# Splitting the FFN's input weights and tokens into high and low fp32r halves, with three products for each one before

## What was changed

The tokens after the layer norm are split once: ScalarE rounds them to fp32r (`h_hi`), VectorE subtracts this from them (`h_lo`). The input weights of tile f + 2 are split in the same way in four quarters while tile f is worked on, the high halves into four rotating buffers and the low ones over the loaded weights. For every tile but the first, each f32 product of `up` becomes three fp32r products: high by high, high by low, low by high. The `down` products stay f32. The split of tile 1 is made just after the attention.

```diff
+        F_HI = [M_LA, M_LA + 8 * D, M_WOWN, M_WOWN + 8 * D]
+        f_hi = [at(f"f_hi{j}", [P, 2, KC, P], o, F32R) for j, o in enumerate(F_HI)]
+        f_lo = [at(f"f_lo{s}", [P, 2, KC, P], M_HTOK + 12288 * s, F32R) for s in F_SLOTS]
+        h_hi = at("h_hi", [P, KC, OWN], M_LN, F32R)
+        h_lo = at("h_lo", [P, KC, OWN], M_LN + 4 * KC * OWN, F32R)
...
+        def quarter_of(tile, quarter):
+            return tile[:, quarter // 2, 4 * (quarter % 2):4 * (quarter % 2) + 4, :]
+
+        def act_f_high(act, f, quarters):
+
+            for q in quarters:
+                if q == 0:
+                    act.wait_ge(f_loaded[f % len(F_SLOTS)], 16 + 32 * (f // len(F_SLOTS) + 1))
+                    if f <= 2:
+                        act.wait_ge(S["score_done"], NT)
+                    elif f <= 4:
+                        act.wait_ge(S["mix_done"], 3)
+                    else:
+                        act.wait_ge(S["f_done"], 2 * (f - 4) + 2)
+                nc.scalar.activation(quarter_of(f_hi[(f - 1) % 4], q), quarter_of(f_in[f % len(F_SLOTS)], q), ACT.Copy).then_inc(S["w_high"], 1)
+
+        def dve_f_low(dve, f, quarters):
+            for q in quarters:
+                s = f % len(F_SLOTS)
+                dve.wait_ge(S["w_high"], split_count(f, q))
+                nc.vector.tensor_tensor(quarter_of(f_lo[s], q), quarter_of(f_in[s], q), quarter_of(f_hi[(f - 1) % 4], q).bitcast(F32), sub
+                                        ).then_inc(S["w_low"], 1)
...
         def pe_ffn(pe):
+            def up_split(f):
+
+                if f >= 2:
+                    pe.wait_ge(S["gated"], f - 1)
+                for part in range(2):
+                    o = ps[:, 2 * (f % 2) + part, 0:OWN]
+                    for k in range(KC):
+                        if k % 4 == 0:
+                            if f == 1 and part == 0:
+                                pe.wait_ge(S["hT_out"], X_BEHIND + k // 4 + 1)
+                            pe.wait_ge(S["w_low"], split_count(f, 2 * part + k // 4))
+                        hi, lo = f_hi[(f - 1) % 4][:, part, k, :], f_lo[f % len(F_SLOTS)][:, part, k, :]
+                        mm(o, hi, h_hi[:, k, :], start=k == 0, stop=False)
+                        mm(o, hi, h_lo[:, k, :], start=False, stop=False)
+                        last = mm(o, lo, h_hi[:, k, :], start=False, stop=k == KC - 1)
+                    last.then_inc(S["f_done"], 1)
+
             def up(f):
+                if f:
+                    up_split(f)
+                    return
...
             for f in range(FC):
+                if f == 0:
+                    act_h_high(act)
                 conv(f)
+                if f + 2 < FC:
+                    act_f_high(act, f + 2, (0, 1))
                 silu(f)
+                if f + 2 < FC:
+                    act_f_high(act, f + 2, (2, 3))
...
                 nc.vector.scalar_tensor_tensor(out=x, in0=ext[f % FR][:, 0:OWN], scalar=pc[:, w:w + 1], in1=x, op0=mult, op1=add).then_inc(S["conv_b"], 1)
+                if f + 2 < FC:
+                    dve_f_low(dve, f + 2, (0, 1))
                 dve.wait_ge(S["silu_done"], f + 1)
...
                 nc.vector.tensor_tensor(gf[f % FR][:, :], x, ps[:, 2 * (f % 2) + 1, 0:OWN], mult).then_inc(S["gated"], 1)
+                if f + 2 < FC:
+                    dve_f_low(dve, f + 2, (2, 3))
```

More of the change, by code:

```diff
@@ L310, in build @@
         f_down = [at(f"f_down{s}", [P, D], M_HTOK + 12288 * s + 8192) for s in F_SLOTS]
+        F_HI = [M_LA, M_LA + 8 * D, M_WOWN, M_WOWN + 8 * D]
+        f_hi = [at(f"f_hi{j}", [P, 2, KC, P], o, F32R) for j, o in enumerate(F_HI)]
+        assert M_LA + 16 * D <= la_at[1]
+        f_lo = [at(f"f_lo{s}", [P, 2, KC, P], M_HTOK + 12288 * s, F32R) for s in F_SLOTS]
+        h_hi = at("h_hi", [P, KC, OWN], M_LN, F32R)
+        h_lo = at("h_lo", [P, KC, OWN], M_LN + 4 * KC * OWN, F32R)
         r1 = at("r1", [P, KC, OWN], M_ZT)
@@ L1803, in act_norm, with split_count @@
                 nc.scalar.activation(h1T[:, k, :], r1[:, k, :], ACT.Identity, bias=pc[:, b + k:b + k + 1], scale=pc[:, g + k:g + k + 1]).then_inc(S["h_out"], 1)
-        def pe_ffn(pe):
+        X_BEHIND, W_BEHIND = 2 * NT, 4
+        def split_count(f, quarter):
+            return W_BEHIND + 4 * (f - 1) + quarter + 1
+        def quarter_of(tile, quarter):
[11 more added lines that the diff above has]
+                nc.scalar.activation(quarter_of(f_hi[(f - 1) % 4], q), quarter_of(f_in[f % len(F_SLOTS)], q), ACT.Copy).then_inc(S["w_high"], 1)
@@ new lines, in dve_f_low, with act_h_high @@
+        def dve_f_low(dve, f, quarters):
[4 more added lines that the diff above has]
+                                        ).then_inc(S["w_low"], 1)
+        def act_h_high(act):
+            for h in range(2):
+                norm_wait(act, 0, 4 * h + 3)
+                nc.scalar.activation(h_hi[:, 4 * h:4 * h + 4, :], h1T[:, 4 * h:4 * h + 4, :], ACT.Copy).then_inc(S["x_high"], 1)
@@ new lines, in dve_h_low @@
+        def dve_h_low(dve):
+            for h in range(2):
+                k = slice(4 * h, 4 * h + 4)
+                norm_wait(dve, 0, 4 * h + 3)
+                dve.wait_ge(S["x_high"], X_BEHIND + h + 1)
+                nc.vector.tensor_tensor(h_lo[:, k, :], h1T[:, k, :], h_hi[:, k, :].bitcast(F32), sub).then_inc(S["hT_out"], 1)
+        def pe_ffn(pe):
+            def up_split(f):
[13 more added lines that the diff above has]
+                    last.then_inc(S["f_done"], 1)
@@ L1807, in up @@
             def up(f):
+                if f:
+                    up_split(f)
+                    return
                 s = f % len(F_SLOTS)
                 pe.wait_ge(f_loaded[s], 16 + 32 * (f // len(F_SLOTS) + 1))
-                if f >= 2:
-                    pe.wait_ge(S["gated"], f - 1)
                 for part in range(2):
@@ L1858, in dve_ffn @@
                 x = cv[f % FR][:, :]
+                if f == 0:
+                    dve_h_low(dve)
                 dve.wait_ge(S["conv_a"], f + 1)
@@ L1947, in _ @@
             act_attend(act)
+            act_f_high(act, 1, range(4))
             act_om(act)
@@ L1973, in _ @@
             dve_attend(dve)
+            dve_f_low(dve, 1, range(4))
             dve_om(dve)
```

## The computation

```python
def conv_ffn(h, conv_prev, w_ffn_in, conv_w, conv_b, w_down):
    T = h.shape[1]
    a, up = jnp.split(h @ w_ffn_in, [D_FF], axis=-1)          # h: (T, 1024), w_ffn_in: (1024, 5632)
    ext = jnp.concatenate([conv_prev.astype(a.dtype), a], axis=1)
    conv = conv_b + sum(conv_w[j] * ext[:, j:j + T] for j in range(CONV_W))
    return (jax.nn.silu(conv) * up) @ w_down, ext[:, T:]
...
        h1 = layer_norm(DN_ALPHA * h + mix, ln1_g, ln1_b)
        ffn, conv_prompt = conv_ffn(h1, ..., *ffn_w)
        h = layer_norm(DN_ALPHA * h1 + ffn, ln2_g, ln2_b)
```

## Baseline

| | before |
|---|---|
| time, median of 3 runs | 465.38 us (464.72 to 465.86) |
| profiled execution, its own time | 442.0 us |
| its span on the slowest core | 439.8 us |
| TensorE busy | 424.7 us, 97% of the span |
| VectorE, ScalarE, GpSimd busy | 41%, 29%, 14% |
| chain that ended last, share of TensorE | 87%; of that 18% of the span in line 1816 (`up`) and 9% in line 1823 (`down`) |
| 350 to 400 us, inside the FFN | TensorE busy 50.00 of 50 us, VectorE 9.21, ScalarE 9.02, GpSimd 5.11, DMA share 0.83, 286 GB/s |

### One profiled run, no edit

The page is one execution under the profiler, slowest core; times in us unless marked ns, Lnnn a source line. Parts: engine busy times, 40 slices in busy tenths (PEclk is TensorE's granted clock), DMA queues, the critical chain, the costliest instruction groups (busy, mean ns, idle before and its releaser), DMA issues.

```text
span 439.8 us, 8403 instructions; the slowest of 8 cores (437.6 to 439.8 us)
## 1 busy us (share of the span) xinstructions
PE 424.7 (97%) x3519; PEld 395.9 (90%) x3519; DVE 178.3 (41%) x463; ACT 128.1 (29%) x311; POOL 60.9 (14%) x137
## 2 busy tenths in 40 slices
PE   9899999999999999999999999999999999999991
PEld 9799998999987779867899998899999999999991
DVE  2698789467464001644323424115211111111125
ACT  1623333376351000624221352004311111111104
POOL 2124234100134210240000000000111111111000
PEclk9999999999999999899999999999999999999997
DMA  7999000167259101680620000069779887882001
GB/s 181 291 347 345 26 2 1 53 190 243 91 175 250 56 18 64 223 275 1 197 90 1 1 0 1 1 189 311 271 275 289 288 287 281 293 288 104 1 6 50
DMA packets 18651, 66.63 MB, mean 152 GB/s; under 512 B 2270, under 2 KB 6178, under 8 KB 15670
## 3 DMA queue, kind: packets, MB, share of 16 engines
q1 hardware_dynamic: 17206, 61.38, 42.9%
q0 software_dynamic: 1408, 4.72, 3.4%
HBM read 63.91 MB, written 2.18 MB: 150 GB/s over the span
## 4 chain that ended last, share of the span: by engine, by line
PE 87%; DVE 4%; ACT 3%; DMA 3%; issue 1%; SPq 0%; POOL 0%; DVEq 0%
PE ps L1816 18%; PE ps L1823 9%; PE ps L1532 7%; PE ps L957 7%; PE ps L823 4%; PE ps L1711 3%; PE ps L625 3%; PE ps L634 3%; PE ps L626 3%; DMA w_pre<-in_w_pre 3%; PE ps L1501 2%; PE ps L1293 2%; PE ps L1515 2%; PE ps L1502 2%; PE ps L1503 2%; PE ps L608 2%
## 5 line engine op out<-in xcount | busy, mean ns | idle before, releaser
L1816 PE MATMUL ps<-h1T,f_in 128*128 128x134 f32 x704 | 84.7, 278 | 0.0
L1816 PEld LDWEIGHTS ps<-h1T,f_in 128*128 128x128 f32 x704 | 82.5, 190 | 0.3
L1823 PE MATMUL ps<-gf,f_down 128*128 128x134 f32 x352 | 43.6, 278 | 0.0
L1823 PEld LDWEIGHTS ps<-gf,f_down 128*128 128x128 f32 x352 | 41.8, 190 | 0.0
L1860 DVE SCALAR_TENSOR_TENSOR cv<-ext,pc,cv 128x134 f32<-128x134 f32 x22 | 8.0, 363 | 83.0 <-ACT cv L1844 83.0
L1532 PE MATMUL ps<-pt,zt 128*128 128x128 f32 x288 | 33.5, 275 | 0.0
L1532 PEld LDWEIGHTS ps<-pt,zt 128*128 128x128 f32 x288 | 32.8, 192 | 0.0
L957 PE MATMUL ps<-kk,htok 128*128 128x256 f32 (+1 forms) x128 | 31.0, 391 | 0.0
L823 PE MATMUL ps<-hT_own,w_own 128*128 128x134 f32 x240 | 28.8, 278 | 0.8 <-ACT kT L835 0.8
L823 PEld LDWEIGHTS ps<-hT_own,w_own 128*128 128x128 f32 x240 | 28.0, 189 | 1.1 <-issue 1.0
L1843 ACT ACTIVATE ext<-ps 128x134 f32<-128x134 f32 x22 | 6.2, 283 | 77.3 <-PE ps L1816 77.3
(11 more groups left out here) (336 smaller groups left out, 756.1 us busy)
## 6 DMA issues: line engine op xcount, KB each, us to landing
f_in<-in_w_ffn SPq DMA_DIRECT2D x22, 1024.0 KB, 7.1
f_down<-in_w_down SPq DMA_DIRECT2D x22, 512.0 KB, 8.5
w_own<-in_w_own SPq DMA_DIRECT2D x15, 512.0 KB, 8.5
htok<-in_x_rows SPq DMA_DIRECT2D x8, 512.0 KB, 13.8
w_o<-in_w_o SPq DMA_DIRECT2D x1, 4096.0 KB, 18.1
w_uq<-in_w_uq SPq DMA_DIRECT2D x3, 512.0 KB, 4.5
out_latents<-zt SPq DMA_DIRECT2D x1, 1296.0 KB, 8.3
w_pre<-in_w_pre SPq DMA_DIRECT2D x2, 608.0 KB, 10.4
```

Source lines behind the costliest of these rows:

```text
L1816: last = mm(ps[:, 2 * (f % 2) + part, 0:OWN], f_in[s][:, part, k, :], h1T[:, k, :], start=k == 0, stop=k == KC - 1)
L1823: last = mm(acc_tile(n), f_down[s][:, P * n:P * n + P], gf[f % FR][:, :], start=f == 0 and n % 3 == 0, stop=f == FC - 1, skip_group_check= ...
```

## Expected

TensorE was taken to bound the kernel in the FFN: 48 fp32r instructions at 0.112 us make 5.38 us a tile, 1.71 us more, +36 us in 21 tiles. Added to the 465.38 us median this gave 501 us, range 491 to 513.

## Timing with the edit

The kernel now needs 8.0% more time.

The change makes the kernel slower: the ratio of its time to that of the kernel before is 1.0799, with a 95% interval of 1.0784 to 1.0814. In some executions some or all of the cores were granted 0.82 to 0.94 of TensorE's clock on average and not 0.99, and took longer (near 465 us for the kernel before, as the 465.38 us shown ahead, and 547.9 us in one execution of the kernel after); the ratio leaves these out and compares 441.8 to 442.6 us with 477.0 to 478.1 us. So at an equal clock the change costs about 35 us; put on 465.38 us the ratio gives 465.38 x 1.0799 = 502.6 us. The plain medians of all executions measured together are 464.58 us (10 of the kernel before) and 477.71 us (9 of the kernel after).

What follows compares the result with a forecast made beforehand.

Steps and rivals of the forecast that it cites:

- TensorE bounds the FFN, and its instructions are the whole price: In the FFN TensorE is busy without a gap, other engines wait; all of the +36 us is on the path.
- An fp32r instruction costs 0.112 us, because of its weight load: FFN input products: each brings its own load of 128 weight columns that the next load can't share; taken as 0.112 us.
- The input part: Input product of an FFN tile: 48 fp32r instructions replace 32 f32 ones of 3.67 us, 5.38 us, 1.71 us more.
- the two readings: Weight-load price: 0.81 ns a column gives 104 ns for 128 columns; 128-column transposes come no closer than 0.106 us.
- The splits and the transfers hide: FFN: four ScalarE copies and four VectorE subtractions a tile, 4 x 0.55 us on each, hide; transfers get more time.
- The strongest counter: FFN products: loads hide behind one pass, 0.068 us each, 3.26 us a tile, -9 us, 457 us; any faster outcome 0.11.
- Its price for the moving side: FFN fp32r products: about a cycle a column and 12 ns, which at 134 columns gives 0.068 us.
- Worse than forecast: FFN fp32r products: a larger loss possible, since no fp32r row has fewer than 256 columns; no size or own chance.
- The forecast time, 501 us: Whole kernel: 501 us, 491 to 513; faster 0.11, within 0.3% 0.04, slower 0.85.
- step of +36 us: FFN input products: 1.71 us more a tile in 21 of the 22 tiles, +36 us, all on the path.

## Afterwards

### Why the forecast direction and size held, and where it missed

The change costs 35 us, 442 to 477.7 us. The main cause: each of the fp32r instructions pays for a load of 128 columns of weights, and with only one pass of 134 tokens to stream, that load sets the distance between them, 0.1118 us. Three such instructions replaced two f32 ones at 0.1146 us, 1.68 us more in each of 21 tiles. With half of the weight columns in most products and all the tokens the distance fell to 0.0644 us and the kernel to 433.7 us; with half of the tokens and all the weight columns it stayed at 0.111 us at the same granted clock. With one of the three products left out the kernel took 440.1 us, 37.6 us less.

- **TensorE bounds the FFN, and its instructions are the whole price.** Held. The span grew by 36.3 us, TensorE's busy time by 36.5 us, and it is busy in all of the 50 us from 350 to 400 us, before and after.
- **An fp32r instruction costs 0.112 us, because of its weight load.** Held: 0.1118 us. It had been read from durations of loads of 32 and 128 columns (110 and 188 ns) and from transposes 0.106 us apart. The input part was forecast at 5.38 us a tile and took 5.39; 21 tiles of 1.71 us more were forecast and were 1.68. The last digits are in part luck: the two readings give 0.104 (0.81 x 128 ns) and 0.106 us, and the 0.112 was taken above them without a row for the rest; with 0.106 us the sum would have been 48 x 0.106 - 3.67 = 1.42 us a tile, 30 us.
  The Trainium skill, "TensorE: Matmul & The Clock Gate", section "LDWEIGHTS (loading the stationary operand)", puts a load at its column count divided by 1.2, in ns; for 128 columns that is an estimate of 107 ns. The distances of 0.111 to 0.112 us at the full granted clock agree, with some 5 ns left over; the load rows themselves last 188 to 192 ns and overlap, and at half of the clock the distance, 0.2125 us, is twice that figure.
- **The splits and the transfers hide.** Held in effect, too low in size: a quarter's high half and its low half were put at 0.55 us each and took 0.626 us on ScalarE and 0.685 us on VectorE. The 0.55 was called a scaling of 0.28 us for 134 columns, but 0.28 x 512 / 134 is 1.07 us, so that term had no working behind it. With the splits made and f32 products kept, TensorE had no gap in its tiles, and the two cores that were granted 0.99 of the clock took 437.4 and 440.4 us, beside 437.6 to 439.8 us in the kernel before. In the change TensorE never waits for a transfer in the 50 us from 350 to 400 us.
- **The strongest counter, 0.068 us an instruction and 457 us, if the loads hid.** It did not come, since a load of 128 columns is longer than one pass of 134. Its price for the moving side was not far off: with loads of 64 columns the distance was 0.0644 us, so the pass takes no more than that.
- **Worse than forecast, since no fp32r product of under 256 columns had been seen.** It did not come: products of 134 tokens stood 0.1118 us apart, and products of 64 tokens 0.111 at the same granted clock.
- **The forecast time, 501 us.** Its step of +36 us was right (+35 us), its base was not: the step was worked out from a trace of 442 us and added to a median of 465.38 us. The change measured 477.7 us beside 442, and 1.0799 times 465.38 us would be 502.6 us. The profiled execution's own time, 442.0 us, was on the page and is the base that belongs to its trace.

### What to carry to other kernels

Count weight loads, not only passes: price an instruction at the longer of its weight columns (128 took 0.111 us here, 64 less than 0.065) and its passes over the moving columns. In each of the two instructions of an f32 product of 134 columns, two passes (an estimate of 2 x 134 / 2.4 GHz = 112 ns, beside the 0.1146 us measured) are about as long as the load, so cutting the product into three one-pass products with three loads is a loss. The halves can pay where the moving side is long; that is an estimate from rows of earlier stages of this kernel, and no run tried it. An fp32r product of 256 columns comes every 0.119 us there, three of them 0.357 us, while an f32 instruction of 256 columns takes 26.2 / 112 = 0.234 us, two of them 0.468 us; its group in the kernel before (busy us, mean ns of one):

```profile
L957 PE MATMUL ps<-kk,htok 128*128 128x256 f32 x112 | 26.2, 386 | 0.0
```

And add a difference read from a trace to the time of the execution that was traced.

### What the runs showed of the hardware beyond that

With all 134 tokens in 2 and 64 tokens in 22 of every 24 products, TensorE was granted 1.00 in some stretches of the FFN and 0.50 in others (2.4 and 1.2 GHz), while it was busy in all of them, and the kernel took 528.5 us in its one run; all eight cores had a mean of 0.89 to 0.91. In the profiled execution of the change, with 134 tokens in every product, it was granted 1.00 from 310 to 460 us. The distance of the products went with that clock, 0.111 us at 1.00 against 0.2125 at 0.50. Why the clock fell is not shown.

GpSimd's small copies into the convolution's input, of 2 columns, took 529 ns on average in the kernel after and 184 ns before; in the tiles looked at in the kernel after, such a copy takes 0.58 us and VectorE's split runs beside it, which no run tried as the cause. GpSimd was busy 6.50 of 50 us there, so nothing came of it.
